# Where the modulation weights are multiplied in a one-core decoder step: four pieces in the projections, twelve over thirty attention heads

## The chip, the cores and the metric

The kernel runs on one core of a Trainium2 chip. The metric is the device time of one execution in microseconds (us); less is better. The engines are named as in the profile: PE is TensorE (matmuls and transposes), DVE is VectorE, ACT is ScalarE, POOL is GpSimd, and SP issues most of the loads. Each engine works through its own list of instructions in order, and semaphores make one wait for another.

## The reference, cut to what matters

One layer of a decoder: a prompt of 512 tokens and 8 sequences of 8 new tokens, model width 1024. The modulation `mod` is one row vector for the prompt and eight for the sequences, multiplied by a 1024 x 6144 weight matrix `ada_w`.

```python
def decoder_layer(x, c, mix_fn, ada_w_l, ada_b_l, ...):
    mod = (c @ ada_w_l + ada_b_l)[:, None, :]
    sh1, sc1, g1, sh2, sc2, g2 = jnp.split(mod, 6, axis=-1)
    h = rms_norm(x, ln1_pre_l) * (1 + sc1) + sh1
    mixed, new_state = mix_fn(h @ w_in_l)        # u, q, k, v, qi, ki, wi; pooling and sparse attention
    x = x + g1 * rms_norm(mixed @ w_out_l, ln1_post_l)
    h = rms_norm(x, ln2_pre_l) * (1 + sc2) + sh2
    f = jnp.square(jax.nn.relu(h @ w_ff1_l)) @ w_ff2_l
    x = x + g2 * rms_norm(f, ln2_post_l)
```

`sh1` and `sc1` are needed before the projections. `g1`, `sh2`, `sc2` and `g2` are needed only after the attention, so their products can be put anywhere between the projections and the output projection.

## The kernel before, in words

The whole program is written out by hand, engine by engine. The weights are read from HBM in pieces of up to 1 MB. The list `plan_pieces` gives the order of the pieces; the place of a piece in it is its number `n`. From piece 10 on, piece `n` goes into slot `n % 2` of the two-slot buffer `raw` (`raw_slot`), and SP issues its load (`load_piece`) only when the piece before it in that slot has been read: a modulation piece (`ada`) when PE has multiplied it, any other when its low half has been made. SP issues loads strictly in the order of the list.

A projection piece is split into two halves in reduced precision: ACT makes the high half (`split_hi_of`, shown by the profile as `w_split<-raw`), DVE the low half (`split_lo`); for the two pieces of u, POOL makes the low half. PE multiplies three products of halves (`project`). After a projection, ACT copies its results out of PSUM, and splits the weight piece that is due next (`pair_rows`, `two_on`).

The 24 modulation pieces need no split. Two pieces, an even and an odd one, hold the two halves of the sum over 1024 rows for 512 columns of `mod`. `modulation(i)` on PE multiplies one piece in four 32-column matmuls (8 records in the profile), the odd piece of a pair finishes the PSUM bank, and `modulation(i)` on ACT then copies the bank to `mod_rows`. Pieces 0 to 7 (`sh1`, `sc1`) come at the start. The other sixteen come in the attention stage: 12 to 19 give `sh2` and `sc2`, 8 to 11 give `g1`, 20 to 23 give `g2`. The values of `sh2` and `sc2` are also turned to columns, in four quarters (`turned_quarter`: matmuls with 9 columns), and DVE adds the bias (`add_bias`) and, after the last quarter, the gain (`scale_gains`).

The attention of the prompt is a software pipeline over `n`, 32 pairs of token block and head (4 blocks of 128 tokens, 8 heads); block `t` has keys of length 128 (t + 1). In step `n`, PE makes the logits of heads `n` and `n + 1` when `n` is even (`lg`), from n = 5 on the values of two earlier heads when `n` is odd (`pv`), the transposes of the probabilities of head `n - 2` (`pT`), and then, when `n` is even and from 2 to 32, one modulation piece, in the order `FILL`. The quarters stand at the ends of steps `MOD_AT` = 7, 11, 15, 19. DVE in step `n` makes the row peaks of head `n`, the low half of the transposed probabilities of head `n - 3`, and the scaling of head `n - 1`; ACT makes the exponentials of head `n`, the high half of the transposes of head `n - 2`, and in the odd step after an odd piece its copy to `mod_rows`, as the last thing of that step.

A PSUM bank is handed round in a fixed order (`plan_banks`): `claim` on PE waits until the former holder of the bank has been copied out. The modulation pairs and the quarters share banks 0 and 1 in the attention stage:

```python
        if n >= 2 and n % 4 == 0 and n <= NT * H:
            take(("ada", FILL[n // 2 - 1]), n // 4 % 2)
        if n in MOD_AT:
            take(("modT", 1, MOD_AT.index(n)), (MOD_AT.index(n) + 1) % 2)
```

After the attention stage the transposes of the cached keys (`turn_pages`, banks 0 to 2) and the attention of the sample sequences follow, while 16 MB of cache pages and output weights are loaded; the first of them are issued by SP when the last logits stand, and further ones when PE has turned earlier pages.

Of the kernel before, what the change touches and what calls it, by code (L numbers as in the profile page):

```python
# [24 lines left out]
NT = TP // 128  # L25
# [93 lines left out]

FILL = [*range(12, 20), *range(8, 12), *range(20, 24)]  # L120

def plan_pieces():

    p = [("ada", 0), ("ada", 1), ("ada", 4), ("ada", 5), ("qi", 0)]
    p += [("ada", 2), ("ada", 3), ("qi", 1), ("ada", 6), ("ada", 7)]
    p += [("kiwi", 0), ("k", 0), ("k", 1), ("q", 0), ("u", 0)]
    p += [("u", 1), ("q", 1), ("v", 0), ("v", 1), ("poolw", 0)]
    p += [("ada", i) for i in FILL]
    p += [("wo", i) for i in range(4)]  # L130
    for f in range(QF):
        p += [("w1", 4 * f + i) for i in range(4)] + [("w2", 4 * f + i) for i in range(4)]
    return p
# [41 lines left out]
SQUARE, ROOT = plan_norms()  # L175
MOD_AT = (7, 11, 15, 19)

def plan_banks():
# [3 lines left out]
    def take(key, bank):  # L183
        count[bank] += 1
        use[key] = (bank, count[bank])
# [16 lines left out]
    for bp in range(4):  # L202
        take(("kxT", bp), 5)
        take(("ixS", bp), 6), take(("ixSn", bp), 7)
        if bp == 0:
            take("scS", 3), take("scSn", 4)
    take("hist", 5)
    for kind, i in (("k", 0), ("k", 1), ("q", 0), ("u", 0), ("u", 1), ("q", 1)):
        take((kind, 2 * i), 0), take((kind, 2 * i + 1), 1), take((kind + "R", i), 2), take((kind + "S", i), 2)
# [8 lines left out]
    for n in range(NT * H + 4):  # L218
        if n < NT * H:
            take(("lg", n), 3 + n % 2)  # L220
        if n >= 5 and n % 2 == 1:
            take(("pv", (n - 5) // 2), 6 + n // 2 % 2)
        if 2 <= n <= NT * H + 1:
            take(("pT", n - 2), 5 if n % 2 else 2)
        if n >= 2 and n % 4 == 0 and n <= NT * H:
            take(("ada", FILL[n // 2 - 1]), n // 4 % 2)
        if n in MOD_AT:
            take(("modT", 1, MOD_AT.index(n)), (MOD_AT.index(n) + 1) % 2)
# [43 lines left out]
def build_program(nc, a, o, spans):  # L272
    ctx = ExitStack()
    with ctx:
# [150 lines left out]
        def free(ins, key):  # L425

            ins.then_inc(bank_free[USE[key][0]], 1)
# [103 lines left out]
        def _(sp):  # L531
# [44 lines left out]
            sp.wait_ge(S["table_in"], 16)  # L576
            for n in range(AT[("k", 0)], AT[("ada", 12)] + 2):
                load_piece(n)
                for i in range(len(page), min(len(page) + 4, DB * NPG)):
                    page.append(sp.value_load(table[0:1, i:i + 1], min_val=0, max_val=ck.shape[0] - 1))  # L580
# [11 lines left out]
            for b in range(2):  # L592
                load_pages(b, ck, k_rooms, k_page_in)
            for n in range(AT[("ada", 12)] + 2, AT[("wo", 0)]):
                load_piece(n)
# [165 lines left out]
        def _(pe):  # L761
# [73 lines left out]
            def keep_busy(bank, n):  # L835

                for _ in range(n):
                    mm(psum[bank][:, :], cc("ident"), cst[:, 0:512], True, True)
# [144 lines left out]
            def steps(work, n):  # L983
                for _ in range(n):
                    next(work, None)
# [62 lines left out]
            for bp in range(4):  # L1048
# [13 lines left out]
                if bp < 3:  # L1062
                    turn_kidx(bp + 1)
                steps(beside, 4)
                if bp == 0:
                    sc, scn = claim("scS"), claim("scSn")
# [65 lines left out]
            evacuated(pe, ("kxT", 3))  # L1132
            keep_busy(5, 3)
            project("u", 0)
            pe.wait_ge(S["hist_in"], 16)
# [33 lines left out]
            first_channels()  # L1169
            project("q", 1)  # L1170
            evacuated(pe, ("u", 3))
# [30 lines left out]
            for n in range(N_AT + 4):  # L1202
# [25 lines left out]
                if 2 <= n <= N_AT + 1:  # L1228
# [5 lines left out]
                    done(last, ("pT", m))  # L1234
                if 2 <= n <= N_AT and n % 2 == 0:
                    modulation(FILL[n // 2 - 1])
                if n in MOD_AT:
# [174 lines left out]
        def _(act):  # L1412
# [9 lines left out]
            def run(out, in_, func=ACT.Copy, **kw):  # L1422
                return nc.scalar.activation(out, in_, func, **kw)  # L1423
# [185 lines left out]
            def u_chunk(g, out):  # L1609
                if g == 0:  # L1610
                    act.wait_ge(S["u_zero"], 1)
                free(run(u_t[:, g, 16:16 + TP], out[:, :]), ("u", g))

            def u_tail(i, out):
# [12 lines left out]
            pair("u", 1, u_chunk, u_tail)  # L1627
            q_chunk(2, full(act, ("q", 2)))
            for g in range(2):
                last_rows(g)  # L1630
# [43 lines left out]
            for n in range(N_AT + 5):  # L1674
# [23 lines left out]

                if 3 <= n <= N_AT + 1 and n % 2 == 1:
                    if FILL[(n - 3) // 2] % 2:  # L1700
                        modulation(FILL[(n - 3) // 2])

# [115 lines left out]
        def _(dve):  # L1818
# [183 lines left out]
            k_low(3)  # L2002
            lo_until(AT[("k", 1)] + 3)
            some_rounds(9)
# [3 lines left out]
            some_rounds(5)  # L2008
            lo_until(AT[("q", 0)] + 3)
            free(nc.vector.tensor_copy(score_s[:, 0:PAST], full(dve, "scS")[0:TS, :]), "scS")  # L2010
# [5 lines left out]
            for i in range(2):  # L2016
                some_rounds(10)
                lo_until(AT[("u", i)] + 3)
            for c in (2, 3):
                some_rounds(1)  # L2020
                q_low(c)
            lo_until(AT[("q", 1)] + 3)

# [269 lines left out]
```

## Time and profile before

| what | us |
|---|---|
| median of 3 runs (852.76 to 856.09) | 853.03 |
| the profiled execution: its own time | 854.2 |
| the profiled execution: its span, first to last instruction | 852.5 |
| PE busy in the span | 806.4 |
| DVE busy in the span | 434.2 |
| ACT busy in the span | 323.5 |

The span is the part that the profile resolves; 1.7 us of the profiled execution's time lie outside of it. A busy PE is an engine that has matmuls in its pipeline, not one at its peak. In the rows further below, square brackets at the end of a row of a timeline hold the engine's idle time before it and what ended it. A row of busy times by stretch gives the stretch (from:to in us), its length, the busy time and count of PE, of PE's weight loads, of DVE, ACT and POOL, then the clock granted to PE as a share of full speed, the busy share of the DMA engines, and GB/s.

### The profile page before, as it was taken

How to read it: one execution, taken by the hardware profiler on the slowest of the kernel's cores; microseconds unless marked ns; L12 is line 12 of the kernel's file. 1: busy time of each engine (PE TensorE's matmuls, PEld its weight loads, DVE VectorE, ACT ScalarE, POOL GpSimd, SP SyncE).
4: the chain of work that ended last, by engine and by line, in shares of the span. 5: the costliest groups of instructions: out<-in, count | busy, mean ns of one | idle time of the engine just before them, and what ended most of it. 6: DMA issues, size and time to landing. Idle time of an engine off the chain costs nothing.

```text
span 852.5 us, 12650 instructions
## 1 busy us (share of the span) xinstructions
PE 806.4 (95%) x4872; PEld 652.0 (76%) x4872; DVE 434.2 (51%) x812; ACT 323.5 (38%) x623; POOL 112.8 (13%) x158
## 2 busy tenths in 40 slices
PE   6899989999979989899889999999999999999987
PEld 2577567788745666577689988999889988899875
DVE  0533768999668964344645412334424424434355
ACT  4544532233447744324654322333213331234231
POOL 2044303269324320010000000000000000000000
PEclk9999999999979999999999999999999999999999
DMA  9924511213379789472023133122133123132103
GB/s 312 352 76 126 184 51 36 75 50 118 100 259 292 247 302 381 166 232 77 0 73 119 59 99 98 51 99 95 56 97 93 57 99 100 52 97 97 52 0 112
DMA packets 69487, 107.40 MB, mean 126 GB/s; under 512 B 7394, under 2 KB 32558, under 8 KB 69418
## 3 DMA queue, kind: packets, MB, share of 16 engines
q1 hardware_dynamic: 64194, 96.34, 34.0%
q0 software_dynamic: 4000, 8.01, 3.0%
q10 hardware_dynamic: 1232, 2.23, 0.7%
q8 instruction: 39, 0.64, 0.3%
q14 instruction: 22, 0.18, 0.1%
HBM read 101.52 MB, written 6.73 MB: 127 GB/s over the span
## 4 chain that ended last, share of the span: by engine, by line
PE 87%; DVE 4%; DMA 4%; ACT 3%; issue 2%; SPq 1%; DVEq 0%; POOL 0%; ACTq 0%
PE bank L783 83%; PE bank L786 4%; DMA pages<-in_cache_k 1%; DMA raw<-in_w_in 1%; ACT stage L1423 1%; DMA raw<-in_ada_w 1%; ACT w_split L1398 1%; SPq L586 1%; DVE keys L1830 0%; DMA cst<-in_consts 0%; DVE probs L2058 0%; DVE act_lo L1830 0%; DVE probs L2070 0%; DVE tok_lo L1830 0%; ACT tok_hi L1423 0%
## 5 line engine op out<-in xcount | busy, mean ns | idle before, releaser
L783 PE MATMUL bank<-tok_hi,w_split 128*128 128x288 f32 x1024 | 207.2, 296 | 4.5 <-DVE tok_lo L1830 4.5
L783 PEld LDWEIGHTS bank<-tok_hi,w_split 128*128 128x128 f32 x1024 | 165.4, 188 | 5.6 <-ACT tok_hi L1423 3.2
L783 PE MATMUL bank<-w_split,hid_hi 128*128 128x512 f32 x512 | 159.6, 393 | 0.0
L506 DVE TENSOR_TENSOR w_split<-raw,w_split 128x2048 fp32r<-128x2048 f32 (+2 forms) x45 | 101.6, 2259 | 113.1 <-ACT w_split L1398 112.9
L783 PE MATMUL bank<-tok_lo,w_split 128*128 128x288 f32 x512 | 151.3, 295 | 0.0
L1398 ACT ACTIVATE w_split<-raw 128x2048 fp32r<-128x2048 f32 (+2 forms) x48 | 89.4, 1863 | 92.0 <-PE bank L783 89.5
L783 PEld LDWEIGHTS bank<-w_split,hid_hi 128*128 128x128 f32 x512 | 96.3, 189 | 21.1
L783 PE MATMUL bank<-act_hi,w_split 128*128 128x512 f32 (+1 forms) x288 | 101.4, 410 | 1.9 <-DVE act_lo L1830 1.8
L783 PE MATMUL bank<-w_split,hid_lo 128*128 128x512 f32 x256 | 100.2, 392 | 0.0
L783 PEld LDWEIGHTS bank<-tok_lo,w_split 128*128 128x128 f32 x512 | 96.5, 188 | 0.1
L1423 ACT ACTIVATE stage<-bank 128x288 f32<-128x288 f32 (+3 forms) x83 | 36.9, 447 | 112.3 <-PE bank L783 108.6
L783 PEld LDWEIGHTS bank<-act_hi,w_split 128*128 128x128 f32 (+1 forms) x288 | 54.1, 188 | 21.5 <-issue 6.3
L783 PE MATMUL bank<-w_split,act_hi 128*128 128x512 f32 x192 | 61.0, 399 | 0.4 <-DVE act_s L1830 0.4
L2220 DVE TENSOR_TENSOR stage<-stage 128x576 f32<-128x576 f32 x32 | 24.3, 759 | 71.8 <-ACT stage L1423 71.7
L783 PE MATMUL bank<-act_lo,w_split 128*128 128x512 f32 (+1 forms) x144 | 57.0, 395 | 0.0
L783 PEld LDWEIGHTS bank<-w_split,hid_lo 128*128 128x128 f32 x256 | 48.3, 188 | 10.7
L783 PEld LDWEIGHTS bank<-w_split,act_hi 128*128 128x128 f32 x192 | 36.4, 192 | 8.6 <-issue 1.3
L783 PE MATMUL bank<-w_split,act_lo 128*128 128x512 f32 x96 | 37.9, 395 | 0.0
L783 PE MATMUL bank<-w_split,hid_s 128*128 128x512 f32 x128 | 33.3, 404 | 2.2 <-DVE out_t L2245 2.2
L1830 DVE TENSOR_TENSOR hid_lo<-stage,hid_hi 128x512 fp32r<-128x512 f32 x32 | 22.1, 692 | 24.6 <-ACT hid_hi L1423 24.6
L1423 ACT ACTIVATE hid_hi<-stage 128x512 fp32r<-128x512 f32 x32 | 20.2, 632 | 32.2 <-DVE stage L2220 32.2
L1423 ACT ACTIVATE probs<-probs,small 128x128 f32<-128x128 f32 (+4 forms) x36 | 20.9, 581 | 28.7 <-DVE small L2058 18.0
(258 smaller groups left out, 1098.8 us busy)
## 6 DMA issues: line engine op xcount, KB each, us to landing
raw<-in_w_ff SPq DMA_DIRECT2D x32, 1024.0 KB, 5.4
raw<-in_ada_w SPq DMA_DIRECT2D x18, 1024.0 KB, 5.2
raw<-in_w_in SPq DMA_DIRECT2D x10, 1024.0 KB, 5.6
pages<-in_ada_w SPq DMA_DIRECT2D x6, 1024.0 KB, 8.3
pages<-in_cache_k SPq DMA_DIRECT2D x24, 256.0 KB, 4.7
v_pages<-in_cache_v SPq DMA_DIRECT2D x24, 256.0 KB, 5.6
raw<-in_w_out SPq DMA_DIRECT2D x4, 1024.0 KB, 7.8
x_in<-in_x_prompt SPq DMA_DIRECT2D x1, 2048.0 KB, 10.2
```

Source lines behind the costliest of these rows:

```text
L506: return ops.tensor_tensor(lo, r, hi.bitcast(F32), ALU.subtract)
L586: sp.dma_start(rooms[x][:, g, :], cache[bass.ds(page[b * NPG + g], 1)].rearrange("o p n -> (o p) n"))\
L783: return nc.tensor.matmul(out, lhsT, rhs, start=start, stop=stop, skip_group_check=True)
L786: return nc.tensor.transpose(out, in_, cc("ident")[0:k, 0:k])
L1398: return nc.scalar.activation(hi, r, ACT.Copy)
L1423: return nc.scalar.activation(out, in_, func, **kw)
L1830: return nc.vector.tensor_tensor(out, x, hi.bitcast(F32), ALU.subtract)
L2220: nc.vector.tensor_tensor(st, st, st, ALU.mult).then_inc(S["w1_squared"], 1)
```

## The change

Pieces 12 to 15 leave the attention stage. Piece 12 is multiplied at the end of the index scores of the sample sequences, where the first half of q has just been projected; 13 in the middle of the first half of u; 14 before and 15 in the middle of the second half of q. The loads of these four stand among those of u, q and v in the list, so the loads of u 1, q 1, v 0 and v 1 now wait in turn for slots that the four pieces hold. The twelve others stay in the attention stage, at the steps that `FILL_AT` gives: none at steps 10, 16, 26 and 32 any more. The quarters move from steps 7, 11, 15, 19 to 5, 7, 9, 11. The bank of a modulation pair now goes by its place in `FILL_AT`. Where DVE's splits were bounded by piece numbers, they are bounded by the next two split pieces instead, which are the same pieces as before.

```diff
-FILL = [*range(12, 20), *range(8, 12), *range(20, 24)]
+AHEAD = (12, 13, 14, 15)
+FILL_AT = {16: 2, 17: 4, 18: 6, 19: 8, 8: 12, 9: 14, 10: 18, 11: 20, 20: 22, 21: 24, 22: 28, 23: 30}
+FILL = {n: i for i, n in FILL_AT.items()}
...
-    p += [("u", 1), ("q", 1), ("v", 0), ("v", 1), ("poolw", 0)]
-    p += [("ada", i) for i in FILL]
+    p += [("ada", 12), ("ada", 13), ("u", 1), ("q", 1), ("ada", 14), ("ada", 15), ("v", 0), ("v", 1), ("poolw", 0)]
+    p += [("ada", i) for i in FILL_AT]
...
-MOD_AT = (7, 11, 15, 19)
+MOD_AT = (5, 7, 9, 11)
...
+    take(("ada", 13), 5)
     take("hist", 5)
+    take(("ada", 15), 6)
...
-        if n >= 2 and n % 4 == 0 and n <= NT * H:
-            take(("ada", FILL[n // 2 - 1]), n // 4 % 2)
+        if n in FILL and FILL[n] % 2 == 0:
+            take(("ada", FILL[n] + 1), list(FILL_AT).index(FILL[n]) // 2 % 2)
...
                 steps(beside, 4)
+                if bp == 3:
+                    modulation(12)
...
-            keep_busy(5, 3)
-            project("u", 0)
+            keep_busy(7, 3)
+            project("u", 0, lambda: modulation(13))
...
             first_channels()
-            project("q", 1)
+            modulation(14)
+            project("q", 1, lambda: modulation(15))
...
-                if 2 <= n <= N_AT and n % 2 == 0:
-                    modulation(FILL[n // 2 - 1])
+                if n in FILL:
+                    modulation(FILL[n])
...
                 free(run(u_t[:, g, 16:16 + TP], out[:, :]), ("u", g))
+                if g == 0:
+                    modulation(13)
...
             q_chunk(2, full(act, ("q", 2)))
+            modulation(15)
...
-                if 3 <= n <= N_AT + 1 and n % 2 == 1:
-                    if FILL[(n - 3) // 2] % 2:
-                        modulation(FILL[(n - 3) // 2])
+                if n - 1 in FILL and FILL[n - 1] % 2:
+                    modulation(FILL[n - 1])
...
-            lo_until(AT[("q", 0)] + 3)
+            lo_until(two_on("q", 0))
```

How PE's list changes is shown at three places. A modulation piece reads `raw` and `c_pad`, a quarter reads `mod_rows`, logits read `k_hi` and `q_hi`, values read `qiv_hi`, transposes of probabilities read `probs`. The first place is the end of the index scores and the begin of u 0, where `act_s` belongs to q 0 and the rows of `probs` to the scores; before:

```order
L783 MATMUL bank<-w_split,act_s 128x512 x8
L783 MATMUL bank<-probs,near 64x512
L783 MATMUL bank<-probs,near 64x8
L783 MATMUL bank<-cst 128x512 x3
L783 MATMUL bank<-act_hi,w_split 128x512
```

and of the change:

```order
L787 MATMUL bank<-w_split,act_s 128x512 x8
L787 MATMUL bank<-raw,c_pad 32x512 x4
L787 MATMUL bank<-probs,near 64x512
L787 MATMUL bank<-probs,near 64x8
L787 MATMUL bank<-cst 128x512 x3
L787 MATMUL bank<-act_hi,w_split 128x512
```

Four matmuls of piece 12 were put between the two; pieces 13, 14 and 15 stand in the same way in the middle of u 0, ahead of and in the middle of q 1. The second place is PE's list in the attention stage, from the values of step 9 to the values of step 11; before:

```order
L783 MATMUL bank<-turned_hi,qiv_lo 128x256
L786 MATMUL bank<-cst,probs 128x128
L783 MATMUL bank<-k_hi,q_hi 128x256 x2
L783 MATMUL bank<-k_lo,q_hi 128x256 x2
L783 MATMUL bank<-k_hi,q_lo 128x256 x2
L786 MATMUL bank<-cst,probs 128x128 x2
L783 MATMUL bank<-raw,c_pad 32x512 x4
L783 MATMUL bank<-turned_hi,qiv_hi 128x256
```

and of the change:

```order
L787 MATMUL bank<-turned_hi,qiv_lo 128x256
L790 MATMUL bank<-cst,probs 128x128
L787 MATMUL bank<-cst,mod_rows 128x9 x4
L787 MATMUL bank<-k_hi,q_hi 128x256 x2
L787 MATMUL bank<-k_lo,q_hi 128x256 x2
L787 MATMUL bank<-k_hi,q_lo 128x256 x2
L790 MATMUL bank<-cst,probs 128x128 x2
L787 MATMUL bank<-turned_hi,qiv_hi 128x256
```

The third quarter now stands at the end of step 9, ahead of the logits of step 10, and the modulation piece of step 10 is gone. The third place is the end of the stage, from the transposes of steps 31 and 32 to the first values of step 33; before:

```order
L783 MATMUL bank<-turned_hi,qiv_lo 128x256
L786 MATMUL bank<-cst,probs 128x128 x8
L783 MATMUL bank<-raw,c_pad 32x512 x4
L783 MATMUL bank<-turned_hi,qiv_hi 128x256
L783 MATMUL bank<-keys,qiv_hi 128x256
```

and of the change:

```order
L787 MATMUL bank<-turned_hi,qiv_lo 128x256
L790 MATMUL bank<-cst,probs 128x128 x8
L787 MATMUL bank<-turned_hi,qiv_hi 128x256
L787 MATMUL bank<-keys,qiv_hi 128x256
L787 MATMUL bank<-turned_hi,qiv_lo 128x256
```

The last modulation piece, 23, no longer stands in step 32; it is multiplied in step 30, and ACT copies its bank in step 31.

## Rows read from the trace of the kernel before

**Rows 1.** The page: chain that ended last, share of the span by engine

```profile
PE 87%; DVE 4%; DMA 4%; ACT 3%; issue 2%; SPq 1%; DVEq 0%; POOL 0%; ACTq 0%
```

**Rows 2.** Busy time by stretch: u and q 1, then the attention's steps 10 to 31

```profile
149.83:198.43 48.60, 48.60 (x238) 39.62 (x238) 46.61 (x92) 15.92 (x26) 24.16 (x18) 1.00 0.16 51
256.47:301.60 45.13, 42.60 (x323) 26.73 (x323) 42.02 (x136) 32.45 (x95) 16.70 (x25) 1.00 0.83 272
```

**Rows 3.** PE's timeline (start, us, instruction): first modulation piece of the attention stage

```profile
239.62 1.07 PE L783 MATMUL bank<-raw,c_pad 128*32 128x512 f32 x8
240.62 0.33 PE L786 MATMUL bank<-cst,probs 128*128 128x128 f32 x1
```

**Rows 4.** Loads into raw, 60 to 340 us: time from issue to landing

```profile
DMA to landing us min/median/max: 2.6/5.2/9.8
```

**Rows 5.** Timelines of ACT, POOL, DVE: after u 1's high half; low halves of u 1, v 0

```profile
160.09 0.28 ACT L1423 ACTIVATE q_s<-bank 128x128 f32<-128x128 f32 x1 [7.76 <-PE bank L783]
...
152.41 4.59 POOL L506 TENSOR_TENSOR w_split<-raw,w_split 128x2048 fp32r<-128x2048 f32 x1 [4.62 <-ACT w_split L1398]
...
194.56 3.15 DVE L506 TENSOR_TENSOR w_split<-raw,w_split 128x2048 fp32r<-128x2048 f32 x1
```

**Rows 6.** PE's timeline: end of u 0 (transposes after it), end of u 1, begin of v

```profile
167.25 0.57 PE L786 MATMUL bank<-cst,pages 120*128 120x120 f32 x4
181.36 0.27 PE L786 MATMUL bank<-cst,pages 128*128 128x128 f32 x1
201.22 1.20 PE L783 MATMUL bank<-w_split,act_hi 128*128 128x512 f32 x2
```

**Rows 7.** PE's timeline: piece 14, transposes of step 9, logits of step 10, quarter of 11

```profile
246.94 1.93 PE L783 MATMUL bank<-raw,c_pad 128*32 128x512 f32 x8 [2.85 <-DMA raw<-in_ada_w]
255.47 0.41 PE L786 MATMUL bank<-cst,probs 128*128 128x128 f32 x1
255.82 0.39 PE L783 MATMUL bank<-k_hi,q_hi 64*128 64x256 f32 x2
258.41 0.96 PE L783 MATMUL bank<-cst,mod_rows 128*128 128x9 f32 x8
```

**Rows 8.** ACT's timeline: copy of piece 15's bank at the end of step 9

```profile
256.10 0.59 ACT L1423 ACTIVATE mod_rows<-bank 128x512 f32<-128x512 f32 x1
```

**Rows 9.** DVE's timeline: peaks of steps 10, 16 and 20, and what stands before them

```profile
256.47 0.42 DVE L2058 CUSTOM_DVE_ANT_0 probs<-bank,near 128x256 f32<-128x256 f32 x1 [0.62 <-PE bank L783]
...
267.63 0.56 DVE L2058 CUSTOM_DVE_ANT_0 probs<-bank,near 128x384 f32<-128x384 f32 x1 [0.62 <-PE bank L783]
...
274.96 0.20 DVE L1859 TENSOR_TENSOR mod_t<-bank,rows_t 128x36 f32<-128x36 f32 x1
275.26 0.23 DVE L1866 SCALAR_TENSOR_TENSOR mod_t<-mod_t,rows_t 128x72 f32<-128x72 f32 x1
275.77 0.56 DVE L2058 CUSTOM_DVE_ANT_0 probs<-bank,near 128x384 f32<-128x384 f32 x1 [0.28 <-PE bank L783]
```

**Rows 10.** Timelines of PE and DVE at the stage's end, steps 32 to 35

```profile
302.19 1.06 PE L783 MATMUL bank<-raw,c_pad 128*32 128x512 f32 x8
306.59 1.50 PE L786 MATMUL bank<-cst,pages 128*128 128x128 f32 x12 [1.27 <-ACT mod_rows L1423]
307.84 0.37 PE L783 MATMUL bank<-turned_hi,qiv_hi 128*128 128x256 f32 x1
...
301.72 0.69 DVE L1830 TENSOR_TENSOR keys<-bank,turned_hi 128x512 fp32r<-128x512 f32 x1 [0.17 <-ACT turned_hi L1423]
305.99 0.69 DVE L1830 TENSOR_TENSOR keys<-bank,turned_hi 128x512 fp32r<-128x512 f32 x1 [1.76 <-ACT turned_hi L1423]
```

**Rows 11.** Busy time by stretch, as rows 2: steps 6 to 9, and after the stage

```profile
246.94:252.80 5.86, 5.86 (x27) 3.73 (x28) 0.40 (x2) 0.70 (x3) 0.00 (x0) 0.50 0.68 228
252.80:256.74 3.94, 3.94 (x21) 1.67 (x21) 3.20 (x13) 2.29 (x8) 1.46 (x2) 0.62 0.31 75
311.00:312.00 1.00, 1.00 (x10) 0.99 (x11) 0.62 (x2) 0.24 (x2) 0.52 (x4) 1.00 0.07 25
```

More of the change, by code:

```diff
@@ L576, in _ @@
             sp.wait_ge(S["table_in"], 16)
-            for n in range(AT[("k", 0)], AT[("ada", 12)] + 2):
+            for n in range(AT[("k", 0)], AT[("ada", 16)] + 2):
                 load_piece(n)
@@ L593, in _ @@
                 load_pages(b, ck, k_rooms, k_page_in)
-            for n in range(AT[("ada", 12)] + 2, AT[("wo", 0)]):
+            for n in range(AT[("ada", 16)] + 2, AT[("wo", 0)]):
                 load_piece(n)
@@ L2002, in _ @@
             k_low(3)
-            lo_until(AT[("k", 1)] + 3)
+            lo_until(two_on("k", 1))
             some_rounds(9)
@@ L2017, in _ @@
                 some_rounds(10)
-                lo_until(AT[("u", i)] + 3)
+                lo_until(two_on("u", i))
             for c in (2, 3):
@@ L2021, in _ @@
                 q_low(c)
-            lo_until(AT[("q", 1)] + 3)
+            lo_until(two_on("q", 1))
             lo_until(AT[("v", 1)] + 1)
```

## The prediction, made before the changed kernel had run

> **What bounds the kernel now.** I read the chain that ended last first: PE makes up 87% of the span in it [rows 1], so a microsecond of PE is worth a microsecond unless another engine is about to take over. Whether one is must be read stage by stage, and the change takes PE work from one stage and gives it to another; so I took the busy times of both. From 149.83 to 198.43 us (u and q 1) PE has no idle time at all in 48.60 us, and its weight loads are busy for 39.62 of them. From 256.47 to 301.60 us (steps 10 to 31 of the attention) PE is busy for 42.60 of 45.13 us, but DVE for 42.02 as well, or 93%; PE's weight loads fill only 26.73 us, or 59% [rows 2]. So the receiving stage is bound by PE alone, and the giving stage by PE and DVE in turn.
>
> The timelines of the attention stage then show four places that the change touches: in step 6 PE waits 2.85 us for a load [rows 7], after which the clock granted to PE is 0.50 up to 252.80 us and 0.62 up to 256.74 us [rows 11]; from step 10 on DVE waits for PE only at a few places, the ones that matter here being the peaks of steps 10, 16 and 20 [rows 9]; and in step 35 PE waits 1.27 us for a bank that ACT has not yet copied out [rows 10].
>
> **Part 1, four pieces in the projections: +4.0 us.** A modulation piece costs PE 1.00 us in a full-clock stream: it starts at 239.62 us and the next instruction starts at 240.62 us [rows 3]. PE has no gap there to put it in [rows 2], so four pieces cost 4 x 1.00 = 4.0 us. Bounds: nothing, if something else held PE back behind the projections, and 4 x 1.07 (the recorded length) = 4.3. I take 4.0, as no idle time is seen.
>
> The loads of u 1, q 1, v 0 and v 1 come later, each behind a modulation piece; SP's queue holds them in order. I cost this at nothing, and these are the covers. A load lands 5.2 us after issue in the median, 9.8 at most [rows 4]. The load of u 1 is issued when PE has read piece 12, about 149.83 + 1.0 = 150.8 us, and lands between 156.0 and 160.6. ACT, which waits for it before the high half, was idle for 7.76 us up to 160.09 anyway [rows 5]; the half takes about 1.9 us, and the q tail and u's first copies stand behind it. POOL then needs 4.59 us [rows 5]: 162.5 to 167.1, and PE wants u 1 at 167.25 + 0.6 + 2 = 169.9 [rows 6]. The load of v 0 follows the reading of piece 14, which PE reaches at 181.36 + 2 us and some transposes: issue about 184.7, landing 189.9 to 194.5, high half until 191.8 to 196.4. ACT is held up meanwhile, and u's tail waits behind it. DVE splits v 0 at 194.56 for 3.15 us [rows 5] or, at worst, from 196.4 to 199.6; PE starts v at 201.22 + 4 = 205.2 [rows 6]. With the cover gone each microsecond of lateness would be one of PE. ACT's two copies of 0.59 us [rows 8] (pieces 13 and 15) fall into idle time of the same kind.
>
> **Part 2, the quarters earlier: +0.6 us by step 20.** Step 5 gets a quarter ahead of the 2.85 us wait of step 6 [rows 7]. The piece awaited there (14 before, 18 now) is still loaded only when the piece of step 2 has been read, so it lands as late as now: the quarter is hidden, and nothing is gained, since step 7 keeps a quarter.
>
> Step 9 had none and gets one, and there a wait appears. The third quarter takes bank 1, which piece 19 (step 8) now holds, and ACT copies a piece's bank only as the last thing of step 9: 256.10 + 0.59 = 256.69 us [rows 8]. PE is through with the transposes at 255.82 us, where the logits of step 10 start today [rows 7]. So PE waits 0.9 us and then runs the quarter, 0.96 us as recorded [rows 7] and about 0.9 from start to start. The logits of step 10 stand 1.8 us later. Behind them on PE is the whole stage; DVE waits for these logits already now (0.62 us idle before the peaks of step 10, [rows 9]), so all of it passes to DVE. Bounds: 0.9, if ACT is earlier by then, and 2.0.
>
> From there DVE hardly rests, and moves on late. Step 12 gets the gain of 0.23 us, with its semaphore 0.3: 2.1 us late. At step 16 the bias and the wait for PE fall away, 0.20 + 0.62 = 0.8, and at step 20 bias, gain and wait, 0.20 + 0.23 + 0.28 = 0.7 [rows 9]. So the stage is 1.8 + 0.3 - 0.8 - 0.7 = 0.6 us late at step 20. That counts the removed quarters of steps 15 and 19 (0.9 us of PE each) for what DVE lets through.
>
> **Part 3, the pieces of steps 10, 16, 26 and 32: -1.8 us.** At 10, 16 and 26 the piece is 3 us of PE work less, but DVE is by then the later one, and I give it nothing beyond part 2; bounds 0 and -3.0. At step 32 the pipeline runs dry and DVE has room. The values of step 33 stand behind the piece at 302.19 + 1.0 = 303.2 us; without it they need DVE's low half of 301.72 + 0.69 = 302.4. So the last transposes, and ACT and DVE behind them, come 0.75 us earlier: DVE's last low half at 305.2 instead of 305.99, ready at 305.95. The page transposes no longer wait 1.27 us for piece 23's bank, which ACT copies a step earlier now, and PE does them meanwhile. The last values start at 306.0 instead of 307.84 us: -1.8 [rows 10].
>
> **After the stage: no more and no less.** The DMA engines have run dry when the stage ends (busy share 0.07 at 311 to 312 us, [rows 11]), and the next pages are issued when PE turns the first ones; the stretch that the loads bound moves with the end of the stage.
>
> **The sum:** 4.0 + 0.6 - 1.8 = +2.8, say 2.7 us, as the terms are rounded up. The profiled execution took 854.2 us, with a span of 852.5, and would take 856.9; it stands 1.2 us above the median of the runs, 853.03, and I forecast the median: 853.03 + 2.7 = 855.7 us, 0.3% more.
>
> The Trainium skill (Perfetto Trace Analysis, Identifying the Most-Contended Engine) speaks against the change: it says that busy matmuls don't measure how contended TensorE is, that its weight loads do, and that occupancy does for VectorE. This trace agrees (59% against 93% in steps 10 to 31, [rows 2]). Taken strictly, the stage gives nothing back before step 32, not even at steps 16 and 20; this is the third rival below.
>
> **The rivals.** First, PE is the bound of the attention stage after all, as its 42.60 of 45.13 us would have it. Then the three pieces of steps 10, 16 and 26 come back in full, the hidden quarter of step 5 too: 4.0 - 3.0 - 0.9 + 0.9 (the wait of step 9) - 1.8 = -0.8, or 852.2 us. For it speaks that DVE waits for PE at steps 10, 16 and 20; against it that DVE's idle time in the whole stretch is 45.13 - 42.02 = 3.1 us, semaphores among it.
>
> Second, slower: the clock stays at half, or falls again, around step 9. It came back at about 255.8 us (0.62 in the last stretch is 3.0 of 3.94 us at half), with PE running without a gap [rows 11]. Now there come a 0.9 us wait and a quarter of 9-column matmuls in that place. If PE stays at half over another such stretch, 3.0 to 3.4 us, that is 1.5 to 1.7 us lost: 857.3; if it goes through a fall like the present one, (5.86 + 3.0) / 2 = 4.4 us: 860.1. It decides from 1.6 us on. Against it: DVE, not PE, sets the pace soon after.
>
> Third, DVE lets nothing through: 4.0 + 2.1 - 1.8 = +4.3, or 857.3 us.
>
> Fourth, the quarter in step 5 shortens PE's idle time in step 6 from 2.85 to 1.95 us, and the clock stays up: 2.7 - 4.4 = -1.7, or 851.3 us. [...]
>
> Fifth, the four pieces cost nothing in the projections, since DVE is busy for 46.61 of 48.60 us there [rows 2] and could hold PE back behind them: 855.7 - 4.0 = 851.7 us. Against it: PE does not wait there now.
>
> **How the numbers follow.** My case 0.45, the first rival 0.17, the second 0.18, the third 0.10, the fourth 0.05, the fifth 0.05. A difference of 0.5%, 4.3 us, is about what a measurement of this kernel can tell from no change: below 848.8 us is faster, above 857.3 slower. Only the first and fourth together (847.8) would be faster: 0.07 with what I don't see. The second and half of the third are slower: 0.23. That leaves 0.70 for the same. My own case has 854.2 to 857.2 (wait of step 9 between its bounds); the range reaches from the fourth rival to half-way into the second: 851.2 to 858.6.
>
> **What would show it.** In the new profile: PE's 48.60 us of u and q 1 longer by 4 pieces and still without idle time; ACT idle before v 0's high half, DVE not; PE idle 0.9 us behind the transposes of step 9 for ACT's copy to mod_rows; DVE above 93% from step 12 to step 31; no wait of PE for mod_rows in step 35, and the stage about 1.2 us shorter than now from its first logits to the page transposes. I am wrong if PE waits for a split of u 1 or v 0, if DVE waits for PE's logits after step 12 as often as now, or if the clock is at half for longer or not at all.

## The result, and the profile after

The changed kernel takes 858.17 us (median of 6 runs, 851.01 to 860.9) against 853.41 us of the kernel before on the same chip: ratio 1.0054, 95% interval 1.003 to 1.0079. A second set of 8 runs gave 858.3 us and 1.0072 (1.0041 to 1.0104). That is 2.5 us above the forecast of 855.7, inside the range of 851.2 to 858.6 by 0.4 us, and just over the bound of 0.5% on the slow side. Two runs in a slow state, one of the kernel before and one of the kernel e1_bank, are left out of all figures below.

The profiled execution took 858.25 us, with a span of 856.6 us. Its chain of work that ended last, by engine, is that of [rows 1], with one point less for PE and for ACT:

```profile
PE 86%; DMA 4%; DVE 4%; ACT 2%; issue 2%; SPq 1%; DVEq 0%; POOL 0%; ACTq 0%
```

Where did the time go? Ahead of the first instruction that the change touches, PE is already 1.56 us later (136.06 us before, 137.62 after, at the same transposes). The granted clock over the first 40 us was 1.00 before and 0.96 now; that is no effect of the change, as seven of the fourteen profiles of this study have the 0.96, kernels with and without the change among them:

```profile
0.00:40.00 40.00, 29.10 (x143) 15.22 (x144) 11.36 (x22) 20.44 (x32) 4.75 (x13) 1.00 0.98 340
0.00:40.00 40.00, 27.88 (x130) 14.21 (x131) 11.05 (x22) 20.37 (x32) 4.76 (x13) 0.96 0.97 333
```

The first logits of the attention stage come at 240.45 instead of 234.54 us, 5.91 later: the projections cost 4.35 more (the kernel before is the row with L783). The last values start at 313.81 instead of 307.84 us, 5.97 later: the attention stage as a whole gave nothing back in this execution.

```profile
234.54 0.33 PE L783 MATMUL bank<-k_hi,q_hi 64*128 64x128 f32 x2
240.45 0.33 PE L787 MATMUL bank<-k_hi,q_hi 64*128 64x128 f32 x2
```

The next rows show why.

The projections first. These are the engines' busy times of the changed kernel in three stretches (piece 12 to the end of q 1; the matmuls of constants in step 2 to the logits of step 18; from there to the transposes of step 32), with the granted clock behind POOL's column, and below them the last two stretches of the kernel before:

```profile
151.39:204.40 53.01, 53.01 (x270) 40.36 (x270) 50.91 (x98) 17.08 (x28) 28.27 (x19) 1.00 0.39 128
242.56:278.74 36.18, 32.31 (x187) 19.49 (x187) 25.52 (x105) 18.63 (x67) 11.59 (x20) 0.76 0.66 224
278.74:309.34 30.60, 27.77 (x205) 17.58 (x205) 28.85 (x87) 22.27 (x62) 10.79 (x16) 1.00 0.51 163
...
236.68:270.40 33.72, 29.92 (x194) 16.67 (x195) 24.95 (x103) 18.43 (x67) 11.57 (x20) 0.85 0.82 274
270.40:301.60 31.20, 29.45 (x220) 18.66 (x220) 29.32 (x89) 23.23 (x64) 10.79 (x16) 1.00 0.79 258
```

In the first PE has no idle time, as in [rows 2], and four pieces more. The second took 33.72 us before at a clock of 0.85, now 36.18 at 0.76. The third took 31.20 us, now 30.60, both at full clock. So what was lost in the attention stage lies between steps 2 and 18, and the clock is lower there. The second profile of the changed kernel has 36.65 us at 0.81 in that stretch. But one of the kernels below, e2_double (pieces 12 and 14 three times in the projections), whose attention stage is the same, went through it in 33.54 us at 0.90, so the same instructions differ by 2.6 to 3.1 us with the clock and the waits that change with it. The same columns in 5 us stretches:

```profile
245.00:250.00 5.00, 5.00 (x34) 2.22 (x34) 3.56 (x20) 2.44 (x12) 1.69 (x5) 0.81 0.73 231
250.00:255.00 5.00, 4.05 (x31) 2.81 (x31) 3.38 (x14) 2.69 (x11) 1.70 (x3) 0.88 0.99 370
255.00:260.00 5.00, 5.00 (x26) 2.86 (x24) 2.25 (x9) 1.58 (x6) 0.73 (x1) 0.50 0.69 229
260.00:265.00 5.00, 3.48 (x23) 2.89 (x23) 2.61 (x12) 2.75 (x9) 1.47 (x2) 0.84 0.65 211
265.00:270.00 5.00, 5.00 (x29) 3.48 (x27) 3.75 (x15) 2.31 (x9) 1.46 (x2) 0.50 0.00 0
270.00:275.00 5.00, 5.00 (x38) 2.81 (x34) 4.06 (x18) 2.64 (x9) 2.11 (x4) 0.92 0.60 193
```

Before, there was one stretch at half clock, some 10 us long [rows 11]. Now there are three: around 245 us, from 254 to 260, and from 264 to 271.6. The second profile has the last two, but not the one around 245 us. PE's timeline shows what stands there (start, length, idle time ahead and who ended it):

```profile
248.73 1.07 PE L787 MATMUL bank<-raw,c_pad 128*32 128x512 f32 x8
250.30 0.96 PE L787 MATMUL bank<-cst,mod_rows 128*128 128x9 f32 x8
252.94 1.19 PE L787 MATMUL bank<-raw,c_pad 128*32 128x512 f32 x8 [0.94 <-DMA raw<-in_ada_w]
255.08 1.72 PE L787 MATMUL bank<-cst,mod_rows 128*128 128x9 f32 x8
258.07 1.94 PE L787 MATMUL bank<-raw,c_pad 128*32 128x512 f32 x8
261.81 1.06 PE L787 MATMUL bank<-cst,mod_rows 128*128 128x9 f32 x8 [0.85 <-ACT mod_rows L1430]
264.45 0.55 PE L787 MATMUL bank<-turned_hi,qiv_hi 128*128 128x256 f32 x1 [0.66 <-issue]
268.85 1.93 PE L787 MATMUL bank<-raw,c_pad 128*32 128x512 f32 x8
```

The wait of 0.85 us ahead of step 9's quarter is the one forecast; ACT copies piece 19's bank at 261.17 us, right ahead of it, as [rows 8] had it. The quarters of steps 5, 7, 9 and 11 are the rows with 128x9. The wait for the load of step 6 shrank from 2.85 [rows 7] to 0.94 us, chiefly because of the slow start around 245 us: in the second profile, which has the quarter of step 5 but not that fall, it is 2.70 us. The wait of step 9 depends on the clock too. It is 0.85 and 0.86 us in the two profiles that run step 8 at half clock, and 1.55 to 1.84 in three others with the same step 9 that run step 8 at full clock, so that PE is there earlier. The first two rows are from the second profile, the last is from e2_double:

```profile
253.28 1.30 PE L787 MATMUL bank<-raw,c_pad 128*32 128x512 f32 x8 [2.70 <-DMA raw<-in_ada_w]
262.15 1.06 PE L787 MATMUL bank<-cst,mod_rows 128*128 128x9 f32 x8 [0.86 <-ACT mod_rows L1430]
...
259.40 1.06 PE L787 MATMUL bank<-cst,mod_rows 128*128 128x9 f32 x8 [1.55 <-ACT mod_rows L1430]
```

At the end of the stage the answer to [rows 10] is this, with the transposes of step 32 in the kernel before as the last row; PE's first transposes of the pages there wait for nobody now:

```profile
309.34 0.66 PE L790 MATMUL bank<-cst,probs 128*128 128x128 f32 x4 [0.77 <-DVE probs L2079]
...
312.19 1.47 PE L790 MATMUL bank<-cst,pages 128*128 128x128 f32 x12
313.81 0.35 PE L787 MATMUL bank<-turned_hi,qiv_hi 128*128 128x256 f32 x1
...
301.60 0.66 PE L786 MATMUL bank<-cst,probs 128*128 128x128 f32 x4 [0.76 <-DVE probs L2070]
```

From the transposes of step 32 to the last values it was 307.84 - 301.60 = 6.24 us, and is 313.81 - 309.34 = 4.47: the 1.8 us of part 3.

### The profile page after: what moved, and what is told of

Its sections match the earlier page's. It is cut to its first block, busy times and chain, and to the rows that moved or that the text cites. A ratio compares the mean times of both kernels' runs of the same rounds, so it can differ in the third digit from the quotient of the medians.

```text
span 856.6 us, 12650 instructions
## 1 busy us (share of the span) xinstructions
PE 808.6 (94%) x4872; PEld 653.5 (76%) x4872; DVE 436.3 (51%) x812; ACT 323.9 (38%) x623; POOL 115.1 (13%) x158
## 4 chain that ended last, share of the span: by engine, by line
PE 86%; DMA 4%; DVE 4%; ACT 2%; issue 2%; SPq 1%; DVEq 0%; POOL 0%; ACTq 0%
PE bank L787 83%; PE bank L790 3%; DMA raw<-in_ada_w 2%; DMA pages<-in_cache_k 1%; DMA raw<-in_w_in 1%; ACT w_split L1405 1%; ACT stage L1430 1%; SPq L590 1%; DVE keys L1839 1%; DVE probs L2067 0%; DVE act_lo L1839 0%; DVE probs L2079 0%; DVE w_split L510 0%; DVE tok_lo L1839 0%; DVE x_res L2174 0%
## 5 line engine op out<-in xcount | busy, mean ns | idle before, releaser
L510 DVE TENSOR_TENSOR w_split<-raw,w_split 128x2048 fp32r<-128x2048 f32 (+2 forms) x45 | 103.6, 2302 | 115.8 <-ACT w_split L1405 115.6
```

The lines of the kernel that those rows point to most:

```text
L510: return ops.tensor_tensor(lo, r, hi.bitcast(F32), ALU.subtract)
```

## How runs are compared: time at equal clock

Runs of one kernel differ by up to 13 us, and the granted clock goes with it. I call (1 - mean granted clock) x span a run's clock loss. Over all kernels of this study, each with its own level, a microsecond of clock loss goes with 0.79 us of time. So every kernel gets two numbers: its mean clock loss, and its mean time brought to the loss of the kernel before (13.6 us) with 0.79. The second shows work and waits, the first the clock. The error behind ± (+- in the table) is that of the mean. Two runs whose recorded clock of 0.934 doesn't go with their time are left out. The kernel before ran beside the others in three sets, on three chips: its mean clock loss was 13.7, 12.3 and 14.4 us in them, and its mean time at equal loss 853.3 to 853.5. So times at equal loss can be set against each other across the sets, while a clock loss may differ by some 2 us between them.

```
kernel                              runs  median   mean    clock loss    at equal loss
before                                93  853.40  853.36  13.6 +- 0.3   853.4 +- 0.1
changed                               14  858.24  857.93  16.8 +- 1.1   855.4 +- 0.2
e1_bank, e1_again                     23  856.56  855.24  14.4 +- 0.9   854.6 +- 0.2
e2_double                             12  859.40  859.66  14.2 +- 1.2   859.1 +- 0.2
e3_fill                               12  855.74  856.06  13.7 +- 1.0   856.0 +- 0.2
e4_before_fill                        12  851.33  851.01   9.3 +- 0.5   854.4 +- 0.3
e5_old_quarters                       12  852.81  853.40  12.1 +- 0.7   854.5 +- 0.2
e6_double_att                          6  861.15  860.86  17.2 +- 1.6   858.0 +- 0.4
e7_before_end                         11  852.32  852.94  13.7 +- 0.7   852.9 +- 0.3
e9_end_undone                         12  856.47  855.16  12.9 +- 1.1   855.7 +- 0.3
e10_fill                              12  852.07  852.36   9.5 +- 1.0   855.6 +- 0.3
e11_no_keep                           12  851.10  851.10  10.2 +- 1.0   853.8 +- 0.6
```

By the first two lines the change costs 857.93 - 853.36 = 4.6 us in the mean: 855.4 - 853.4 = 2.0 in work and waits, and 0.79 x (16.8 - 13.6) = 2.5 by the clock (terms rounded).

## The experiments

**The four pieces in the projections.** Pieces 12 and 14 are multiplied three times each:

```diff
-                for k4 in range(4):
+                for k4 in [*range(4)] * (3 if i in (12, 14) else 1):
```

> The changed kernel with pieces 12 and 14 multiplied three times each in the projections (the same results, written over): four more pieces of PE work in the stretch of u, q 1. Theory A (PE is the bound there, each piece costs its 1.00 us): +4.0 us, 862.2 us, first logits of the attention stage at 244.4 us instead of 240.45. Rival (the pieces are hidden behind DVE, and the 4.35 us by which the stretch got longer come from elsewhere): 858.2 to 859 us.

At equal loss 859.1 - 855.4 = 3.7 ± 0.3 us for four more pieces. The trace agrees: from the start of piece 12 to the last products of q 1 it is 201.43 - 149.74 = 51.69 us instead of 199.66 - 151.39 = 48.27, PE without a gap in both, and piece 12 three times takes 2.71 us from start to start, so that a repeat costs 0.86 us and not 1.00. PE pays the repeats in full, and the rival that they are hidden is out.

```profile
149.74 2.78 PE L787 MATMUL bank<-raw,c_pad 128*32 128x512 f32 x24
```

The median, 859.40, is short of the 862.2 expected, as these runs lost less by the clock than the changed kernel's. The first logits of the profile, at 240.75 us, can't be set against the 244.4 expected, as that execution had a granted clock of 1.00 over its first 40 us and the changed kernel's had 0.96.

**The wait of step 9 and the quarters.** First the banks alone are swapped:

```diff
-            take(("modT", 1, MOD_AT.index(n)), (MOD_AT.index(n) + 1) % 2)
+            take(("modT", 1, MOD_AT.index(n)), (1, 0, 0, 1)[MOD_AT.index(n)])
```

> The changed kernel with the banks of the four quarters swapped so that the third quarter (step 9) doesn't need the bank that piece 19 holds: PE's wait of 0.85 us for ACT's copy in step 9 should be gone. Theory A (the attention stage lost to waits and the granted clock what it gave back in structure): the stage gets 0.9 us shorter by the wait, and up to 3 us more if the half-clock stretch of 264 to 271.6 us goes with the wait ahead of it: 855 to 857.3 us against 858.2 of the changed kernel. Theory B (DVE lets nothing through): the wait is hidden behind DVE, 858.2 us, within 0.5.

> The changed kernel with the banks of the quarters swapped (no wait in step 9), once more, for more runs. By the first runs: 1.3 us less than the changed kernel at equal clock loss. Theory A (the wait of step 9 is what costs the clock): mean clock loss as the kernel before, 12 to 14 us, median 853 to 855 us. Rival (it is the quarters, close together in steps 5 to 11, and not the wait): loss as the changed kernel, 16 to 17 us, median 856 to 857.5 us.

PE's timeline in the second set's profile has step 9's quarter without a wait:

```profile
252.51 1.07 PE L787 MATMUL bank<-raw,c_pad 128*32 128x512 f32 x8
254.07 0.96 PE L787 MATMUL bank<-cst,mod_rows 128*128 128x9 f32 x8
```

At equal loss, both sets together, it is 0.8 ± 0.3 us less than the changed kernel: the wait's 0.85 us is on the path, and DVE does not hide it. The clock loss is 13.0 us in the first set and 15.6 in the second, 14.4 together, between the changed kernel's and the one before. The medians, 854.38 and 857.72, show how little a dozen runs say when each has one fall of the clock more or less. My expectation for the second set (12 to 14 us) failed; 15.6 lies between it and its rival's 16 to 17. The first set's profile has no fall behind step 9; the second set's has one from 258.7 to 261.6 us, behind the quarter of step 11.

Then the quarters themselves go back to steps 7, 11, 15 and 19, in banks that are free there, with ACT's copies of pieces 9, 11, 21 and 23 behind one quarter each:

```diff
-MOD_AT = (5, 7, 9, 11)
+MOD_AT = (7, 11, 15, 19)
...
-            take(("modT", 1, MOD_AT.index(n)), (MOD_AT.index(n) + 1) % 2)
+            take(("modT", 1, MOD_AT.index(n)), (0, 1, 1, 0)[MOD_AT.index(n)])
...
-                if i in (13, 9):
-                    full(act, ("modT", 0, 1) if i == 13 else ("modT", 1, 3))
+                if i == 13:
+                    full(act, ("modT", 0, 1))
+                if i in (9, 11, 21, 23):
+                    full(act, ("modT", 1, (9, 11, 21, 23).index(i)))
```

> The changed kernel with part 2 undone: the four quarters back in steps 7, 11, 15 and 19 (banks 0, 1, 1, 0, so that none waits for a piece's bank). The prediction's theory: the wait and the quarter of step 9 (1.8 us) are gone and come back in part as the quarters of steps 15 and 19 (0.9 us each, on PE while DVE sets the pace): at equal clock loss 0.6 to 1.5 us less than the changed kernel. Rival (PE is the bound in steps 12 to 20 too): no gain beyond the wait, 0.5 to 0.9 us, and DVE's share in those steps under 93%.

The median is 852.81 us, ratio 1.0007 to the kernel before (0.9986 to 1.0027). At equal loss it is 0.9 ± 0.3 less than the changed kernel, which fits the wait alone; that the quarters' place is worth something by itself doesn't show in these runs. But the clock loss falls from 16.8 to 12.1 us, by 4.6 ± 1.3, worth 3.7 us; the changed kernel's second set, on the same chip, lost 16.9. In its profile (same columns as above) the clock is back at 260 us and holds until 270, where the changed kernel's fell again at 264; it falls once more between 270 and 280 us (0.90 and 0.76), but for less long:

```profile
255.00:260.00 5.00, 5.00 (x26) 2.86 (x24) 2.23 (x9) 1.58 (x6) 0.72 (x1) 0.50 0.66 222
260.00:265.00 5.00, 4.33 (x37) 3.40 (x33) 4.51 (x19) 3.93 (x14) 2.20 (x3) 0.97 0.63 211
265.00:270.00 5.00, 4.72 (x37) 2.30 (x37) 4.80 (x20) 3.43 (x12) 2.64 (x4) 1.00 0.47 157
```

**Who sets the pace in the attention stage.** Pieces 8, 10 and 20 (steps 12, 18 and 22) are multiplied twice:

```diff
-                for k4 in range(4):
+                for k4 in [*range(4)] * (2 if i in (8, 10, 20) else 1):
```

> The changed kernel with pieces 8, 10 and 20 (steps 12, 18 and 22) multiplied twice each: 3.0 us more of PE work in the stretch where the prediction lets DVE set the pace (the same results, written over). The prediction's theory: at most 1 us at equal clock loss, DVE still above 93% there. Rival (the first: PE is the bound of the attention stage): +3.0 us, PE without idle time there.

At equal loss it is 2.6 ± 0.4 us, near the rival's 3.0. The trace says where:

```profile
268.09 3.64 PE L787 MATMUL bank<-raw,c_pad 128*32 128x512 f32 x16
...
280.20 0.45 PE L787 MATMUL bank<-k_hi,q_hi 64*128 64x384 f32 x2 [0.60 <-DVE small L2067]
281.62 1.92 PE L787 MATMUL bank<-raw,c_pad 128*32 128x512 f32 x16
...
289.81 1.92 PE L787 MATMUL bank<-raw,c_pad 128*32 128x512 f32 x16
...
311.61 0.66 PE L790 MATMUL bank<-cst,probs 128*128 128x128 f32 x4 [0.76 <-DVE probs L2079]
```

Step 12's piece runs at half clock: 3.64 us instead of 1.93. From step 18's logits to the transposes of step 32 it is 31.41 us against 30.60: two pieces, 2.0 us of PE, cost 0.81. So DVE sets the pace from step 18 on, as the prediction had it from step 10, and PE does at step 12, where its clock is at half. With the clock full, in the kernel before with its wait filled (e4_before_fill, below), PE waits for DVE as early as step 10's logits:

```profile
253.46 0.38 PE L783 MATMUL bank<-k_hi,q_hi 64*128 64x256 f32 x2 [0.66 <-DVE small L2062]
```

The Trainium skill (Perfetto Trace Analysis, Identifying the Most-Contended Engine) judges TensorE's headroom by its share of peak work and by its weight loads, not by busy matmuls. In the changed kernel that fits the stretch from step 18 on, with weight loads at 17.58 of 30.60 us, and misses the stretch before it, where they fill 19.49 of 36.18 us and the repeat of step 12's piece cost its 1.7 us in full.

**The end of the stage.** Pieces 22 and 23 go back to steps 30 and 32, on top of the kernel with the quarters in their old steps:

```diff
-FILL_AT = {16: 2, 17: 4, 18: 6, 19: 8, 8: 12, 9: 14, 10: 18, 11: 20, 20: 22, 21: 24, 22: 28, 23: 30}
+FILL_AT = {16: 2, 17: 4, 18: 6, 19: 8, 8: 12, 9: 14, 10: 18, 11: 20, 20: 22, 21: 24, 22: 30, 23: 32}
```

> The kernel with the quarters back in their old steps, and part 3 undone in its last place: pieces 22 and 23 in steps 30 and 32, as in the kernel before, instead of 28 and 30. The prediction's theory: the piece ahead of step 33's values and the wait for piece 23's bank (1.27 us) come back, +1.8 us at equal clock loss, median 854.6 us against 852.8. Rival (the wait is hidden, or is only moved): within 0.6 us of 852.8.

PE waits for ACT's copy again, and the last values start 311.33 - 305.60 = 5.73 us behind step 32's transposes, instead of 4.47:

```profile
305.60 0.66 PE L790 MATMUL bank<-cst,probs 128*128 128x128 f32 x4 [0.70 <-DVE probs L2081]
306.19 1.06 PE L787 MATMUL bank<-raw,c_pad 128*32 128x512 f32 x8
310.49 1.09 PE L790 MATMUL bank<-cst,pages 128*128 128x128 f32 x8 [0.74 <-ACT mod_rows L1430]
311.33 0.37 PE L787 MATMUL bank<-turned_hi,qiv_hi 128*128 128x256 f32 x1
```

At equal loss it costs 1.2 ± 0.4 us against the kernel with the quarters in their old steps, which agrees with the 5.73 - 4.47 = 1.26 us of the traces and is short of the 1.8 expected: the wait for ACT's copy is 0.74 us here and not 1.27. The median, 3.7 us higher, would have misled.

The same from the other side, in the kernel before: its last three pieces go to steps 27, 29 and 31.

```diff
-FILL = [*range(12, 20), *range(8, 12), *range(20, 24)]
+ORDER = [*range(12, 20), *range(8, 12), *range(20, 24)]
+STEP = dict(zip(ORDER, [*range(2, 27, 2), 27, 29, 31]))
+FILL = {n: i for i, n in STEP.items()}
...
```

> Part 3 alone: the kernel before with its last three pieces in steps 27, 29 and 31 instead of 28, 30 and 32 (ACT copies the last one a step earlier). The prediction's theory: PE's wait of 1.27 us for piece 23's bank and the piece ahead of the last values are gone, -1.8 us at equal clock loss, 851.5 to 852.5 us in the median. Rival (what is gained there is lost again in the pages behind, or the piece costs as much in step 31): within 0.6 of 853.4 us.

At equal loss it is only 0.5 ± 0.3 us less, nearly the rival's "no gain". The end is 309.06 - 304.65 = 4.41 us instead of 6.24, so the gain is there; but from piece 20 in step 26 to step 32's transposes it is 304.65 - 290.12 = 14.53 us instead of 301.60 - 288.80 = 12.80. The odd steps hold the values' matmuls already, and without a piece in the even steps PE gets to the next values too early and waits:

```profile
296.21 0.36 PE L785 MATMUL bank<-turned_hi,qiv_hi 128*128 128x256 f32 x1 [0.85 <-issue]
298.23 1.06 PE L785 MATMUL bank<-raw,c_pad 128*32 128x512 f32 x8
...
301.62 0.36 PE L785 MATMUL bank<-turned_hi,qiv_hi 128*128 128x256 f32 x1 [0.85 <-issue]
303.65 1.06 PE L785 MATMUL bank<-raw,c_pad 128*32 128x512 f32 x8
```

**The clock by itself.** Matmuls of constants fill PE's wait for the load of step 6: one in the changed kernel, three in the kernel before (there for piece 14).

```diff
                 n = AT[("ada", i)]
+                if i == 18:
+                    mod_bank[0] = claim(("ada", i + 1))
+                    for _ in range(1):
+                        mm(mod_bank[0][:, :], cc("ident"), cst[:, 0:512], True, True)
                 pe.wait_ge(raw_landed[raw_slot(n)], landed_at[n])
...
-                if i % 2 == 0:
+                if i % 2 == 0 and i != 18:
```

> The changed kernel with one 128x512 f32 matmul of constants (0.99 us, overwritten) ahead of PE's wait for the load of piece 18 in step 6, where PE waits 0.94 us in the profile and the granted clock is 0.50 just behind. Theory A (clock): the half-clock stretch of 253.9 to 260.3 us starts later or not at all: up to 3 us less, 855 to 858 us. Rival (the idle time does not set the clock, and the matmul costs its time where the load is in time): 858.2 to 859.2 us, the stretches at half as long as before.

> The kernel before with three such matmuls (2.97 us) ahead of PE's wait of 2.85 us for piece 14 in step 6. Theory A (clock): the half-clock stretch of 245.6 to 255.8 us goes, which cost up to 4.4 us by the prediction's count: 849 to 850.5 us against 853.4. Rival (idle time there does not set the clock, or DVE sets the pace behind it anyway): 853.4 us, within 0.6.

In the kernel before, the fill takes the clock loss from 13.6 to 9.3 us and costs 1.1 ± 0.4 of work: 851.32 us, ratio 0.9973 (0.9948 to 0.9997), against 849 to 850.5 expected, which had no term for the fill's own cost. Its profile has the full clock from 235 to 310 us, where [rows 11] had a half, and PE works through where it waited 2.85 us:

```profile
245.13 2.74 PE L783 MATMUL bank<-cst 128*128 128x512 f32 x6
247.80 1.07 PE L783 MATMUL bank<-raw,c_pad 128*32 128x512 f32 x8
...
250.00:255.00 5.00, 4.09 (x34) 2.24 (x38) 4.04 (x18) 2.78 (x10) 1.78 (x3) 1.00 0.93 282
```

So idle time in step 6 does cost the clock, and through it the time. In the changed kernel one fill costs 0.6 ± 0.3 of work and the loss is 13.7 against 16.8 us, which is 3.1 ± 1.5. In its profile the fall behind step 6 is gone, and the one behind step 9, whose wait is still there, is left:

```profile
255.00:260.00 5.00, 3.22 (x27) 2.00 (x26) 3.33 (x13) 2.55 (x9) 1.46 (x2) 1.00 0.99 338
260.00:265.00 5.00, 4.34 (x27) 3.81 (x23) 3.55 (x14) 2.29 (x8) 1.45 (x2) 0.60 0.16 60
```

**The changed kernel once more**, for the spread of its runs:

> The changed kernel once more, for more runs. A run's clock loss is (1 - mean granted clock) x span; over the 35 runs of the kernel before each microsecond of it costs 0.73 us of time, and its mean is 13.7 us; in the 6 runs of the changed kernel it is 16.6. Theory A (a good part of the slowdown is the clock): mean loss again 1.5 to 4 us above that of the kernel before, and 1.5 to 3 us of difference left at equal loss: 855.5 to 858.5 us. Rival (the lower clock of the 6 runs was chance, the rest is the sum of the prediction): loss within 1 us of the kernel before, median 854.5 to 856 us.

Theory A held: loss 16.9 us, 3.3 above the mean of the kernel before, and 855.6 us at equal loss. The second profile has the same wait in step 9 (0.86 us) and the same falls behind steps 6 and 9, but none around 245 us.

**Better than both?** The quarters in their old steps with two fills ahead of piece 18's load; and then without the three matmuls of constants ahead of u, which is the edit shown:

```diff
...
-            keep_busy(7, 3)
             project("u", 0, lambda: modulation(13))
```

> The quarters back in their old steps, and two matmuls of constants (1.98 us, overwritten) ahead of PE's wait of 1.86 us for piece 18 in step 6. Theory A (clock): mean clock loss 9 to 10 us instead of 12.1, and up to 1 us more of PE work where the load is in time: 850.5 to 852 us. Rival (the fill costs what the clock brings): 852.5 to 853.5 us.

> The same, and without the three matmuls of constants ahead of u, whose results nobody reads (from start to start 2.3 us of PE in the profile of the changed kernel); the split of u's first piece has been done since 146.0 us, 7 us before. If PE is the bound of the projections: another 2.3 us less, 848.2 to 849.7 us. Rival (the clock falls there, or DVE, busy for 57.4 of 60 us in 140 to 200 us, holds the stretch): no gain, 850.5 to 852 us.

The first gives 852.06 us (ratio 0.9973, 0.9943 to 1.0003), the second 851.1 us (0.9971, 0.9936 to 1.0005): 1.8 ± 0.7 us less at equal loss, with u starting at once at 151.73 us and no wait. The loss of the first, 9.5 us, is the one expected, but its fills cost 1.1 ± 0.4 of work, and its median stands at the upper end of the 850.5 to 852. The second's median is only 1 us lower and lies in its rival's range, not in the 848.2 to 849.7 expected. Both are ahead of the changed kernel; ahead of the kernel before, only that one with its own fill is sure, by 0.3%. The runs of the last kernel go from 846.05 to 858.6 us, which leaves its gain over the kernel before open.

## Why the prediction came out as it did

- **Part 1 was right.** 4.0 forecast; 4.35 in the profile, and 3.7 ± 0.3 for four repeats of 0.86 us. The covers held: DVE splits v 0 at 196.76 us and PE wants it at 208.08; ACT was idle ahead of the high halves of u 1 and v 0 (6.18 and 5.95 us), as the idle time in [rows 5] had promised. The fifth rival is out.
- **Part 2 had its wait right (0.9 forecast, 0.85 measured, 0.8 when removed) and its pace wrong.** "DVE-bound from there" holds from step 18 only. The match of the wait owes something to the clock, as [rows 7] and the changed kernel's profile both run step 8 at half clock; at full clock the wait is 1.55 us and more. At step 12, and as far as the traces tell in all of the half-clock stretch, PE sets the pace: from step 2 to step 18 the stage got 2.5 us longer, and at step 20's logits it was 1.6 us late (41.94 us behind the first logits instead of 40.31), not 0.6. At equal loss, all of part 2 is worth 0.9 ± 0.3. DVE was busy for 3.75 and 4.06 of 5 us from 265 to 275 us, not above 93%; from 278.74 to 309.34 it was 28.85 of 30.60, 94%.
- **Part 3 was right at the place it looked at.** 1.8 forecast, 1.77 in the profile; putting the last two pieces back costs 1.2 ± 0.4, and moving the last three pieces of the kernel before to odd steps brings only 0.5 ± 0.3, as the steps from 26 to 32 get longer there.
- **The sum, without the clock, was right in sign and near in size,** +2.7 forecast and 2.0 ± 0.2 at equal loss, but its terms don't make that up. The kernel with the quarters in their old steps stands 1.2 ± 0.2 us above the kernel before at equal loss. With 3.7 to 4.4 us for the four pieces, the attention stage gave 2.5 to 3.2 us back, and part 3's last place is 1.2 ± 0.4 of that. The other 1.3 to 2.0 us (an estimate from these runs, good to some 0.5) are most likely the pieces of steps 10, 16 and 26, to which the sum gave nothing; no run tried them by themselves.
- **The step that failed is the argument against the second rival,** "DVE, not PE, sets the pace soon after". The sum gave the clock nothing. The changed kernel loses 3.2 ± 1.2 us more of it, worth 2.5, and the median of 858.2 lies in that rival's 857.3 to 860.1, for which I had 0.18; the sign "the clock is at half for longer" came true. That the time is inside the range is no merit of the sum: 858.2 is above my own case, which ended at 857.2 (and the bounds given for it, 0.9 and 2.0 for step 9, make only 854.8 to 855.9), and the upper end was half-way into the second rival. The fourth rival's hope failed: the wait of step 6 was 0.94 us in one profile and 2.70 in the other, and the clock was at half behind both.
- **The first rival** is half right: PE counts where its clock is at half, but of the 3.0 us of the pieces taken from steps 10, 16 and 26, 1.8 became PE's waits of 0.66, 0.42 and 0.70 us in the steps after (at 264.45, 276.97 and 297.32 us; the first is shown above, ending in "issue").

Open is what in part 2 pulls the clock down: the wait in step 9, or four quarters of 9-column matmuls within seven steps. All five profiles with the wait of step 9 have the clock at half within 3 us behind it; of the two without the wait but with the quarters there, one has no such fall and the other a short one in step 12. Without the wait the loss is 14.4 ± 0.9 us; with the quarters apart, too, 12.1 ± 0.7. Both may share in it. And e2_double, which has the changed kernel's attention stage, lost 14.2 ± 1.2, so 3.2 us is itself uncertain by more than its error says; falls that have nothing to do with the change, like the one in the first 40 us, are in it too.

## What to carry to other kernels

When work leaves a stage where PE already waits, price the clock as a term of the sum and not only as a rival: find each stretch at half clock in the profile of before, and ask whether the change puts a wait of PE ahead of it or behind it. A share of busy time over a stage hides that PE sets the pace in its slow part and another engine in its fast part; cut the stage where the granted clock changes. And compare kernels at equal clock, or medians of a dozen runs will show differences of 3 us that the next dozen don't.

## What was not expected of the hardware

One program's runs, in the same order of instructions, had mean granted clocks from 0.975 to 0.991 and times from 849.1 to 861.1 us (kernel before, 93 runs on three chips; 34 of them, on one chip, go from 849.3 to 861.1), with 0.77 us of time for a microsecond of clock loss among them. Nor does the length of a wait alone tell whether the clock falls behind it: in the changed kernel 0.94 us in step 6 was followed by 0.50, while in e2_double 1.53 us at the same place was followed by the full clock until 261 us, where it fell behind step 9's wait of 1.55 us:

```profile
252.57 1.06 PE L787 MATMUL bank<-raw,c_pad 128*32 128x512 f32 x8 [1.53 <-DMA raw<-in_ada_w]
...
255.00:260.00 5.00, 3.23 (x26) 1.82 (x26) 3.33 (x13) 2.62 (x10) 1.46 (x2) 1.00 0.88 286
```
